# Router logits from the unnormalized stream, and other steps for the last tiles, in a two-layer trunk on 8 cores

## The chip, the cores and the metric

The kernel runs on all 8 cores of one Trainium2 chip. Each core holds 2048 of the 16384 positions, with a halo of 130 positions in front, and works without the others. The metric is the device time of the slowest core in microseconds (us), lower is better.

## The reference

```python
h = concat([meta, x], axis=1)                  # width 1024, float32
# layer 0
h = h + short_conv_mixer(rms_norm(h, conv_norm_g[0]), conv_w_in, conv_w, conv_w_out)
h = h + hierarchical_moe(rms_norm(h, ffn_norm_g[0]), ...)
# shared keys and values, then layer 1
k_band, v_band = shared_kv(h, kv_norm_g, w_kv, pos)
h = h + sliding_window_attention(rms_norm(h, attn_norm_g[0]), w_q, w_o, sinks, k_band, v_band, pos)
h = h + hierarchical_moe(rms_norm(h, ffn_norm_g[1]), ...)
h = rms_norm(h, final_norm_g)

def rms_norm(x, g): return x * rsqrt(mean(x * x) + eps) * g
def hierarchical_moe(t, ...):                  # t: tokens x 1024, already normed
    g_idx = argmax(t @ rg_w + rg_b)            # 1 of 4 groups
    top_v, top_i = top_k(expert logits of that group (t @ re_w + re_b), 2)
    # out = sum over the 2 experts of weight * (silu(t @ w_gate) * (t @ w_up)) @ w_down, width 256
```

## The kernel before, in words

Five phases follow each other, with a barrier between them: the short convolution of layer 0 with its routing, the experts of layer 0, the stream phase (expert outputs added back, keys, values, queries, attention, and the routing of layer 1), the experts of layer 1, and the final norm. The stream `h` stays in SBUF as float32, channels on partitions. Tokens go in tiles of 256 columns; the convolution has NT0 = 9 tiles (0 to 8), the routing of layer 0 the same 9 (the first of 128 tokens), that of layer 1 has 8 (d = 0 to 7, which are the stream's tiles 1 to 8).

In the convolution and in the stream every engine runs one loop over steps k, and the order in which the engines' queues are filled is written out by hand: each engine, at step k, does what the tables say and then waits on semaphores. In the convolution, step k holds the 24 input products of one (tile, channel block) pair (J_pe, L682, 72 of them), the 3-tap convolution of it on ACT and DVE (L732 to L744 on ACT; u at L808, the taps at L792, y at L820 on DVE), the sum of squares and norm of a coming tile (SQ_AT, SS_AT, RS_AT, XN_AT; L781 on DVE), and for tile t at steps OUT_AT[t] + 0 to 3 four output product groups of 16 products each (WOUT_pe, L694), added into `h` by DVE (L831). A product J(s) waits for y's copy gbs(s - 2) and for u(s - 2).

Routing tile d begins at step ROUTE_AT[d], in the stream at 8(d + 1) + 34. Its own steps are i = 0, 1, 2, ...; in layer 0 they are:
- i = 0: ACT squares the tile of h (L294, SQ_act). i = 1: PE sums the squares (L298), ACT makes rstd by Ln and Exp (L303, L305).
- i = 2, 3: DVE makes x32 = h * gain * rstd in float32, in 8 instructions (L434). i = 3, 4: ACT copies x32 to bfloat16, xnb (L350), in two halves.
- i = 5: PE makes the logits, 16 float32 products of x32 with the 36 router columns (L386; the profile counts 32). They, the transposed rows and the place counts all use PSUM bank 7, so this step waits for cnt of the tile before.
- i = 6: DVE adds the bias (L440) and picks the group (L443 to L450, the "logit group"). i = 7 and 8: the two selections (L455 to L465). PE transposes the rows of the first 128 tokens at i = 7 and of the second at i = 8 (L411); ACT copies them out (rows_act, L366).
- i = 9: ACT takes an Exp (L359). i = 10: PE counts the places (L401, L404), which waits for both row copies; DVE adds the counts (L469, L471). i = 11: POOL computes slots in 10 instructions (L501 to L510), DVE the weights (L475 to L479). i = 12: DVE writes the slots (L483, L484), POOL scatters the rows, 4 indirect DMAs (L163).

ACT takes the routing tiles in falling order within a step, the other engines in rising order. So at step 8d + 23 (i = 0 of tile d + 1, i = 8 of tile d) ACT squares tile d + 1 first and then copies the second rows of tile d.

In layer 1 the steps are the same with route = 4, lg = 5, selections 6 and 7, place = 8, slots = 9, send = 10. x32 there lies in the same memory as the x32 of keys and queries, which POOL writes (XH_pool, L1265), so both sides wait for each other. POOL also makes the bfloat16 queries' input (L1273) and half of the rotary products (L1252, L1254); the attention output products (OPROJ_pe, L1411) of stream tile ti run at steps 8 ti + 28, 29, 32, 33 in bank 5, and DVE adds them (L1577).

At a barrier DVE also makes the table of overflow blocks (overflow_dve, L545 to L567) and then clears the fourth part of the weight arena (L569). In an expert phase the units are 32 experts and the overflow blocks, whose weights POOL gathers by an indirect DMA (load_wo, into the arena or into wov), after 5 gathers of rows (load_xo).

Of the kernel before, what the change touches and what calls it, by code (L numbers as in the profile page):

```python
# [6 lines left out]
F32 = mybir.dt.float32  # L7
BF16 = mybir.dt.bfloat16
ALU = mybir.AluOpType
# [6 lines left out]
NCH = 8  # L16
# [42 lines left out]
OUT_AT = [16, 22] + [8 * t + 11 for t in range(2, NT0)]  # L59
ROUTE_AT = [20, 26] + [8 * t + 15 for t in range(2, NT0)]  # L60
# [24 lines left out]
SOFT = {"x", "win", "wout", "zero", "sc", "sd", "cp", "w", "xo", "wo", "yo", "wk", "wv", "ya", "yb", "cs", "tab", "wq", "woa", "fy"}  # L85
# [5 lines left out]
def build_program():  # L91
# [31 lines left out]
    with ExitStack() as es:  # L123
# [3 lines left out]
        def S(name):  # L127
            if name not in made:
                fresh = name.rstrip("0123456789") in SOFT or not spare
                if name.startswith(("fy", "wx")):  # L130
                    made[name] = loaded.pop()
                else:
                    made[name] = es.enter_context(nc.semaphore(name)) if fresh else spare.pop()
            return made[name]
# [166 lines left out]
        def RS_act(p, idx, rstd, bank, n):  # L301
# [9 lines left out]
        def dispatch_buffers(stack, l, x32):  # L311
# [4 lines left out]
            B["x32"] = x32  # L316
# [6 lines left out]
            B["sel"] = sb(stack, "r_sel", [128, 2, 2, 32], F32)  # L323
            B["sel1"], B["sel2"] = [B["sel"][:, :, i, :] for i in range(2)]
# [6 lines left out]
        nrv = [0]  # L331

        def dispatch_act(l, d, i, B):
# [9 lines left out]
            elif i == 1:  # L343
                act.wait_ge(S("x32"), 8 * D_)
                RS_act("R", D_, B["rstd"], g["bank"], n)
            elif i in (3, 4):
                c = 4 * i - 12
                act.wait_ge(S("rowsT"), b0)
                act.wait_ge(S("x32"), 8 * D_ + c + 4)
                nc.scalar.activation(out=B["xnb"][:, c:c + 4, :n], in_=B["x32"][:, c:c + 4, :n], func=AF.Copy).then_inc(S("xnb"), 1)  # L350
            elif i == g["top"]:
                act.wait_ge(S("gsh"), D_ + 1)
                nc.scalar.activation(out=B["gsh"][:, 0:nb, :], in_=B["gsh"][:, 0:nb, :], func=AF.Exp).then_inc(S("gex"), 1)
                rows_act(l, d, 0, B)
            elif i == g["rows"] + 1 and nb == 2:
                rows_act(l, d, 1, B)
# [11 lines left out]
        def dispatch_pe(l, d, i, B):  # L368
# [3 lines left out]
            if i == 1:  # L372
# [6 lines left out]
            elif i == g["route"]:  # L379
                pe.wait_ge(S("cnt"), D_)  # L380
                pe.wait_ge(S("lnR"), D_ + 1)
                pe.wait_ge(S("rw%d" % l), 32)
                for b in range(nb):
                    for c in range(NCH):
                        pe.wait_ge(S("x32"), 8 * D_ + c + 1)
                        mm = nc.tensor.matmul(ps[:, 3584 + 64 * b:3584 + 64 * b + 36], lhsT=B["x32"][:, c, 128 * b:128 * b + 128], rhs=B["wr"][:, c, :],  # L386
                                              start=(c == 0), stop=(c == NCH - 1))
                mm.then_inc(S("logits"), 1)
            elif i == g["rows"]:
# [5 lines left out]
            elif i == g["place"]:  # L395
# [18 lines left out]
        def dispatch_dve(l, d, i, B, gi, xk_read=0, xq_read=0):  # L414
# [12 lines left out]
            if i in (2, 3):  # L427
                dve.wait_ge(S("rsR"), D_ + 1)
                dve.wait_ge(S("logits"), D_)
                dve.wait_ge(S("xnb"), 2 * D_)  # L430
                dve.wait_ge(S("xk"), xk_read)
                dve.wait_ge(S("xq"), xq_read)
                for c in range(4 * i - 8, 4 * i - 4):
# [1432 lines left out]
```

## Time and profile before

| what | us |
|---|---|
| median of 3 runs | 1780.65 |
| lowest and highest | 1757.41, 1788.09 |
| the profiled execution, whole | 1759.29 |
| its span on core 3, the slowest | 1757.5 |
| spans of the 8 cores | 1726.7 to 1757.5 |
| PE, DVE, ACT, POOL busy on core 3 | 1257.3, 848.1, 746.4, 738.6 |

The phases on core 3 by the profile's first and last instructions: convolution to about 405, table and start of experts to about 425, experts to about 790, stream to about 1300, table to about 1320, experts to about 1655, final norm to the end. Each text below names engines as PE (TensorE), PEld (its weight loads), DVE (VectorE), ACT (ScalarE), POOL (GpSimd), SP (SyncE). L12 is line 12 of the kernel before.

### The profile page before, as it was taken

What the parts mean: (1) busy time and instruction counts of PE and PEld (TensorE: products, weight loads), DVE (VectorE), ACT (ScalarE), POOL (GpSimd) and SP (SyncE); (2) the same over time, 40 slices, a digit from 0 to 9 for tenths busy, and PEclk for the clock granted to TensorE, in tenths of its full rate; (3) what the DMA queues carried; (4) which work ended last, traced back from release to release, by engine and by line L of the source; (5) the groups of instructions that cost most, each with busy time, mean ns of one, the idle gap of its engine ahead of it and who ended that gap; (6) DMA issues with size and microseconds to landing.
All of it is one profiled execution on the core that took longest, in us unless ns stands there. A gap on an engine that the chain in (4) does not pass through costs nothing.

```text
span 1757.5 us, 34125 instructions; the slowest of 8 cores (1726.7 to 1757.5 us)
## 1 busy us (share of the span) xinstructions
PE 1257.3 (72%) x11490; PEld 964.0 (55%) x11490; DVE 848.1 (48%) x1947; ACT 746.4 (42%) x1197; POOL 738.6 (42%) x920
## 2 busy tenths in 40 slices
PE   2898899963576976872568786778726877888553
PEld 2787788853464765651335564554524655666442
DVE  2567576655222222221357778777652322322277
ACT  2454354431232432332367766666412333333253
POOL 2011423234232433314687667664242333333387
PEclk8999899976798998985778888888857999999855
DMA  9998987982799898979877544445446899999695
GB/s 167 241 149 189 163 125 125 174 144 84 165 244 228 212 255 191 223 202 200 168 137 142 112 121 99 88 85 98 106 181 146 222 248 248 248 265 254 207 316 189
DMA packets 108973, 314.60 MB, mean 179 GB/s; under 512 B 36803, under 2 KB 47427, under 8 KB 98388
## 3 DMA queue, kind: packets, MB, share of 16 engines
q0 software_dynamic: 58800, 178.10, 56.0%
q1 hardware_dynamic: 50004, 134.33, 22.4%
q8 instruction: 96, 1.57, 0.4%
q14 instruction: 73, 0.60, 0.1%
HBM read 566.13 MB, written 163.58 MB: 415 GB/s over the span
## 4 chain that ended last, share of the span: by engine, by line
PE 38%; DMA 23%; DVE 15%; issue 11%; POOL 8%; ACT 4%; DVEq 1%; POOLq 0%; ACTq 0%; SPq 0%
DMA sb_arena<-wcat,sb_o_rw 11%; PE psb L1016 9%; PE psb L682 7%; DMA sb_wov<-wcat,sb_o_rw 6%; PE psb L1040 5%; PE psb L386 4%; PE psb L1360 3%; DMA ys<-sb_yh 3%; PE psb L694 2%; PE psb L979 2%; DMA sb_arena<-w_in 2%; POOL sb_xq L1273 2%; POOL sb_y L159 1%; PE psb L1411 1%; PE psb L298 1%
## 5 line engine op out<-in xcount | busy, mean ns | idle before, releaser
L1125 DVE TENSOR_TENSOR sb_hd<-psb,sb_sil 128x256 bf16<-128x256 f32 (+1 forms) x128 | 58.6, 458 | 481.0 <-PE psb L1016 448.4
L682 PE MATMUL psb<-sb_xnA,sb_arena 128*128 128x256 bf16 (+1 forms) x1728 | 204.3, 281 | 22.5 <-DVE sb_xnA L781 12.1
L682 PEld LDWEIGHTS psb<-sb_xnA,sb_arena 128*128 128x128 bf16 x1728 | 170.1, 104 | 46.6 <-issue 23.8
L1040 PE MATMUL psb<-sb_arena,sb_hd 128*128 128x512 bf16 (+1 forms) x640 | 166.5, 391 | 0.6 <-ACT sb_yo L1087 0.3
L1016 PEld LDWEIGHTS psb<-sb_xT,sb_arena 128*128 128x128 bf16 x2048 | 144.0, 99 | 25.9 <-issue 25.2
L1016 PE MATMUL psb<-sb_xT,sb_arena 128*128 128x160 bf16 x2048 | 156.1, 236 | 0.7 <-ACT sb_sil L1073 0.7
L1083 ACT ACTIVATE sb_yh<-psb 32x1024 f32<-32x1024 f32 x64 | 64.8, 1013 | 184.2 <-PE psb L1040 171.7
L159 POOL DMA_INDIRECT sb_xo<-xs,sb_o_rx x64 | 65.8, 1028 | 183.3 <-PE psb L979 140.9
L1016 PE MATMUL psb<-sb_xU,sb_arena 128*128 128x128 bf16 x1024 | 71.7, 235 | 76.6 <-DMA sb_arena<-wcat,sb_o_rw 76.6
L1073 ACT ACTIVATE sb_sil<-psb 128x256 f32<-128x256 f32 (+1 forms) x128 | 52.6, 411 | 168.3 <-PE psb L1016 163.5
L1016 PE MATMUL psb<-sb_xU,sb_wov 128*128 128x128 bf16 x1024 | 73.3, 238 | 70.5 <-DMA sb_wov<-wcat,sb_o_rw 70.2
L1064 ACT ACTIVATE sb_xT<-psb 128x1024 bf16<-128x1024 bf16 x64 | 65.5, 1024 | 123.7 <-PE psb L979 121.0
L1016 PEld LDWEIGHTS psb<-sb_xU,sb_arena 128*128 128x128 bf16 x1024 | 66.8, 107 | 90.4 <-issue 89.4
L1016 PEld LDWEIGHTS psb<-sb_xU,sb_wov 128*128 128x128 bf16 x1024 | 68.5, 108 | 83.9 <-issue 82.4
L163 POOL DMA_INDIRECT xs<-sb_xr,sb_slot x66 | 71.0, 1076 | 86.1 <-DVE sb_slot L484 41.4
L578 POOL DMA_DIRECT2D wb<-wcat x99 | 53.3, 545 | 98.3 <-PE psb L682 98.0
L1040 PEld LDWEIGHTS psb<-sb_arena,sb_hd 128*128 128x128 bf16 (+1 forms) x640 | 54.8, 100 | 71.0 <-issue 35.2
L159 POOL DMA_INDIRECT sb_y<-ys,sb_slot x66 | 71.8, 1088 | 40.3 <-PE psb L1421 20.9
L159 POOL DMA_INDIRECT sb_wov<-wcat,sb_o_rw x32 | 32.3, 1010 | 132.9 <-PE psb L1040 112.1
L1360 PE MATMUL psb<-sb_xq,sb_arena 128*128 128x256 bf16 x512 | 70.0, 297 | 23.6 <-POOL sb_xq L1273 12.5
L163 POOL DMA_INDIRECT ys<-sb_yo,sb_o_rx x64 | 64.4, 1007 | 53.4 <-ACT sb_yo L1087 37.9
L1134 DVE COPY sb_ym<-psb 128x1024 f32<-128x1024 f32 x64 | 78.1, 1221 | 17.0 <-PE psb L1040 16.5
(209 smaller groups left out, 2877.6 us busy)
## 6 DMA issues: line engine op xcount, KB each, us to landing
wb<-wcat POOLq DMA_DIRECT2D x99, 512.0 KB, 11.2
sb_arena<-wb SPq DMA_DIRECT2D x33, 1024.0 KB
ys<-sb_ym SPq DMA_DIRECT2D x64, 512.0 KB
sb_arena<-wcat POOLq DMA_DIRECT2D x31, 1024.0 KB
sb_arena<-wb SPq DMA_DIRECT2D x33, 512.0 KB
sb_xg<-xs SPq DMA_DIRECT2D x64, 256.0 KB
sb_arena<-wcat POOLq DMA_DIRECT2D x31, 512.0 KB
xs<-sb_zrow SPq DMA_DIRECT2D x1, 10240.0 KB, 119.0
```

Of the source, the lines that this page charges most:

```text
L159: return nc.gpsimd.indirect_dma_start(out=out, out_offset=None, in_=src, in_offset=bass.IndirectOffsetOnAxis(ap=idx, axis=0), bounds_check ...
L163: return nc.gpsimd.indirect_dma_start(out=dst, out_offset=bass.IndirectOffsetOnAxis(ap=idx, axis=0), in_=src, in_offset=None, bounds_check ...
L386: mm = nc.tensor.matmul(ps[:, 3584 + 64 * b:3584 + 64 * b + 36], lhsT=B["x32"][:, c, 128 * b:128 * b + 128], rhs=B["wr"][:, c, :], start=( ...
L578: nc.gpsimd.dma_start(out=dst, in_=src).then_inc(S("cp%d%d" % (l, i % 4)), 16)
L682: mm = nc.tensor.matmul(ph(bank, half, n), lhsT=wcol(j, c, part), rhs=xn[ti % 2][:, c, :n], start=(c == 0), stop=(c == NCH - 1))
L1016: mm = nc.tensor.matmul(ps[:, bank * 512 + f * n:bank * 512 + (f + 1) * n], lhsT=w_[:, col:col + 128], rhs=x_[:, c, 0:n], start=(c == 0), ...
L1040: mm = nc.tensor.matmul(ps[0:b - a, (bank + half) * 512:(bank + half + 1) * 512], lhsT=hd[G % 2][:, f, a:b], rhs=w_[:, col:col + 512], sta ...
L1064: nc.scalar.activation(out=xT[gm(l, i) % 5][:, :, 0:128], in_=ps[:, (n % 2) * 512:(n % 2) * 512 + 512].bitcast(BF16).rearrange("p (c x) -> ...
L1083: nc.scalar.activation(out=yh[g % 2][:], in_=ps[0:T2, 3072:4096], func=AF.Copy).then_inc(S("y67"), 1)
L1125: nc.vector.tensor_tensor(out=hd[G % 2][:, :, 0:n], in0=ps[:, 1536:1536 + 2 * n].rearrange("p (f x) -> p f x", f=2), in1=sil[G % 2][:, :, ...
L1134: nc.vector.tensor_copy(out=ym[g % 2][:], in_=ps[:, 2048:3072]).then_inc(S("ymc"), 1)
L1360: mm = nc.tensor.matmul(ph(4, half, n), lhsT=w3[:, c, col + half * 128:col + half * 128 + 128], rhs=x_[:, c, :n], start=(c == 0), stop=(c ...
```

## The change

The logits are made from `h` itself and router weights that DVE multiplies by the norm gain once per layer (route_gain). Two one-row products bring rstd to the token partitions, and DVE multiplies the logits by it while it adds the bias. x32 of the routing is gone in both layers: DVE writes xnb in bfloat16 directly, and ACT's two copies fall away. The step tables change, the last tile's slots are made on DVE (slots_dve), and the clearing of the arena's fourth part moves from the barrier into the expert phase, behind the first transposed rows' copy.

```diff
-OUT_AT = [16, 22] + [8 * t + 11 for t in range(2, NT0)]
-ROUTE_AT = [20, 26] + [8 * t + 15 for t in range(2, NT0)]
+OUT_AT = [[a, a+1, a+2, a+3] for a in [16, 22] + [8*t + 11 for t in range(2, NT0-1)]] + [[8*NT0+3, 8*NT0+3, 8*NT0+4, 8*NT0+4]]
+ROUTE_AT = [20, 26] + [8 * t + 15 for t in range(2, NT0 - 1)] + [8 * NT0 + 5]
-STAGE = [dict(route=5, lg=6, top=7, rows=7, dvx=9, place=10, slots=11, send=12, bank=6),
-         dict(route=4, lg=5, top=6, rows=6, dvx=8, place=8, slots=9, send=10, bank=7)]
+STAGE = [dict(ss=2, route=4, lg=5, top=6, rows=7, dvx=8, place=9, slots=10, send=11, bank=6),
+         dict(ss=1, route=4, lg=5, top=6, rows=6, dvx=8, place=8, slots=9, send=10, bank=7)]
# dispatch_act: the squares at i = 0; RS_act at i == ss, waiting for xnb and rt; no copy of x32
# dispatch_pe, i == route:
-                pe.wait_ge(S("lnR"), D_ + 1)
+                pe.wait_ge(S("rsR"), D_ + 1)
+                pe.wait_ge(S(("hadd", "oadd")[l]), 4 * d + 4)
-                        pe.wait_ge(S("x32"), 8 * D_ + c + 1)
-                        nc.tensor.matmul(ps[:, 3584 + 64*b:...], lhsT=B["x32"][:, c, ...], rhs=B["wr"][:, c, :], ...)
+                        nc.tensor.matmul(ps[:, LOGITS + 64*b:...], lhsT=h[:, c, ...], rhs=B["wr"][:, c, :], ...)
+                for b in range(nb):
+                    mm = nc.tensor.matmul(ps[:, LOGITS+128+b:LOGITS+129+b], lhsT=B["rstd"][0:1, 128*b:128*b+128], rhs=c_one32[0:1, 0:1], ...)
# dispatch_dve, i - ss in (1, 2): xnb in two halves of 4, waiting for rsR and rowsT; i == lg:
-                nc.vector.tensor_tensor(out=T("lg"), in0=ps[...], in1=row(B["rb"][:], 36), op=ALU.add)
+                nc.vector.tensor_copy(out=T("rt"), in_=ps[:, LOGITS + 128:LOGITS + 128 + nb].unsqueeze(2)).then_inc(S("rt"), 1)
+                dve.wait_ge(S("rt"), D_ + 1)
+                for b in range(nb):
+                    mm = nc.vector.scalar_tensor_tensor(out=B["lg"][:, b, :], in0=ps[:, LOGITS + 64*b:...], scalar=B["rt"][:, b, :],
+                                                        in1=B["rb"][:], op0=ALU.mult, op1=ALU.add)
# i == place, for the last tile of a layer: slots_dve, 8 instructions, in place of POOL's 10
# overflow_dve -> moe_dve
                     XT_dve(0)
+                    dve.wait_ge(S("table"), 3 * l + 1)
+                    nc.vector.memset(arena[:, 3, :].bitcast(F32), 0.0).then_inc(S("table"), 1)
# stream
-OUT = (28, 29, 32, 33)
+OUT = [(28, 29, 32, 33)] * (NT - 2) + [(28, 29, 30, 31), (28, 28, 29, 29)]     # the last tile's odd groups in bank 4
+ROUTE_FROM = [8 * (d + 1) + 34 for d in range(NT - 3)] + [8 * (NT - 2) + 33, 8 * (NT - 1) + 32]
-                    if ti >= 5:    # in XH_pool
-                        pool.wait_ge(S("logits"), tile_id(1, ti - 5) + 1)
-                        pool.wait_ge(S("xnb"), 2 * tile_id(1, ti - 5) + 2)
```

Semaphores are also drawn from the retired ones in another order. The number of input products, output products and router products of each tile stays.

## Rows read from the trace of the kernel before

**Rows 1.** Cores: span and mean granted clock, by die.
```profile
die 0 (median of its cores): 1747.3 us, clock 0.845
die 1 (median of its cores): 1744.1 us, clock 0.846
```
**Rows 2.** Stages: length, busy us (instructions) PE, PEld, DVE, ACT, POOL; clock, DMA share, GB/s.
```profile
120.00:360.00 240.00, 216.17 (x1902) 189.67 (x1899) 159.38 (x506) 109.74 (x265) 66.46 (x120) 0.94 0.89 157
360.00:405.00 45.00, 25.37 (x178) 21.57 (x178) 22.71 (x87) 11.66 (x15) 19.35 (x38) 0.65 0.55 108
980.00:1160.00 180.00, 140.32 (x1034) 96.83 (x1033) 142.83 (x314) 118.44 (x166) 117.74 (x146) 0.87 0.50 111
```
**Rows 3.** Waits, 66 to 362 us: who waited for whom, total us, times, longest.
```profile
PE psb L298 <- ACT sb_sqR L294: 9.1, 4, 2.9
PE psb L694 <- DVE sb_y L820: 2.2, 4, 0.7
```
**Rows 4.** Timeline, convolution: start, us, engine, line, operation [idle before <-releaser].
```profile
178.82 6.32 PE L386 MATMUL psb<-sb_wr,sb_xn 128*128 128x36 f32 x32 [4.23 <-DVE sb_cnt L471]
...
206.12 1.16 PE L298 MATMUL psb<-sb_sqR,sb_onesb 128*128 128x256 bf16 x8 [3.05 <-issue]
...
207.07 4.37 PE L682 MATMUL psb<-sb_xnA,sb_arena 128*128 128x256 bf16 x24
...
320.53 1.03 PE L298 MATMUL psb<-sb_sqR,sb_onesb 128*128 128x256 bf16 x8 [1.97 <-ACT sb_sqR L294]
```
**Rows 5.** Timeline of one tile's steps, 303 to 321 us.
```profile
303.52 2.79 PE L682 MATMUL psb<-sb_xnA,sb_arena 128*128 128x256 bf16 x24
...
306.56 0.42 DVE L808 TENSOR_TENSOR sb_u<-psb,sb_gcs 128x256 f32<-128x256 f32 x1 [3.42 <-ACT sb_gcs L732]
...
309.81 0.23 DVE L440 TENSOR_TENSOR sb_r_lg<-psb,sb_rb 128x72 f32<-128x72 f32 x1
...
312.38 0.42 DVE L808 TENSOR_TENSOR sb_u<-psb,sb_gcs 128x256 f32<-128x256 f32 x1 [0.31 <-DVE sb_r_em L450]
...
315.24 0.21 DVE L455 TENSOR_REDUCE sb_r_v<-sb_r_em 128x2 f32<-128x64 f32 x1
...
317.41 0.42 DVE L808 TENSOR_TENSOR sb_u<-psb,sb_gcs 128x256 f32<-128x256 f32 x1 [0.31 <-DVE sb_r_em L461]
...
318.49 1.89 ACT L294 ACTIVATE sb_sqR<-sb_h 128x2048 bf16<-128x2048 f32 x1
...
320.29 1.00 ACT L366 ACTIVATE sb_xr<-psb 128x1024 bf16<-128x1024 bf16 x1
```
**Rows 6.** Timeline, end of the convolution.
```profile
386.69 5.41 PE L386 MATMUL psb<-sb_wr,sb_xn 128*128 128x36 f32 x24 [0.98 <-DVE sb_xn L434]
...
399.63 0.31 POOL L501 TENSOR_TENSOR sb_r_pick<-sb_r_pos,sb_cst_sb 128x64 f32<-128x64 f32 x1 [5.10 <-DVE sb_cnt L471]
...
404.46 0.29 DVE L483 TENSOR_REDUCE sb_r_sf<-sb_r_pick 128x4 f32<-128x128 f32 x1 [3.78 <-POOL sb_r_pick L510]
```
**Rows 7.** Timeline and chain, start of the experts of layer 0.
```profile
420.92 2.62 DVE sb_arena L569
423.54 0.74 DVE sb_xT L1116 x4
...
427.40 0.99 POOL L159 DMA_INDIRECT sb_arena<-wcat,sb_o_rw  x1 [0.27 <-issue]
...
434.59 0.99 POOL L159 DMA_INDIRECT sb_wov<-wcat,sb_o_rw  x1 [6.20 <-DVE sb_wov L1140]
```
**Rows 8.** Chain that ended last, end of the stream.
```profile
1270.18 0.69 DVE sb_h L1577
...
1279.25 0.50 DVE sb_arena L434
...
1279.88 7.02 PE psb L386 x32
```
**Rows 9.** Timeline, one logit group of the stream.
```profile
1000.40 4.65 DVE L448 TENSOR_TENSOR sb_r_gm<-sb_r_gm,sb_r_tm 128x8 f32<-128x8 f32 x1
```

More of the change, by code:

```diff
@@ L128, in S @@
             if name not in made:
[L129 to L133, printed above, removed]
+                pool_of = loaded if name.rstrip("0123456789") in SOFT else spare
+                made[name] = pool_of.pop() if pool_of else es.enter_context(nc.semaphore(name))
             return made[name]
@@ L342, in dispatch_act @@
                 SQ_act("R", B["sq"], t0, n, 0, NCH)
-            elif i == 1:
-                act.wait_ge(S("x32"), 8 * D_)
+            if i == g["ss"]:
+                act.wait_ge(S("xnb"), 2 * D_)
+                act.wait_ge(S("rt"), D_)
                 RS_act("R", D_, B["rstd"], g["bank"], n)
[L346 to L351, printed above, removed]
+            if i == g["top"]:
                 act.wait_ge(S("gsh"), D_ + 1)
                 nc.scalar.activation(out=B["gsh"][:, 0:nb, :], in_=B["gsh"][:, 0:nb, :], func=AF.Exp).then_inc(S("gex"), 1)
+            if i == g["rows"]:
                 rows_act(l, d, 0, B)
@@ L394, in dispatch_pe @@
                 rows_pe(l, d, 1, B)
-            elif i == g["place"]:
+            if i == g["place"]:
                 pe.wait_ge(S("xr"), b0 + nb)
@@ L412, in rows_pe, with route_gain, dispatch_dve @@
             mm.then_inc(S("rowsT"), 1)
-        def dispatch_dve(l, d, i, B, gi, xk_read=0, xq_read=0):
+        def route_gain(l, B):
+            dve.wait_ge(S("rw%d" % l), 32)
+            nc.vector.tensor_tensor(out=B["wr"][:], in0=B["wr"][:], in1=gains[:, (1, 4)[l], :].unsqueeze(2).to_broadcast([128, NCH, 36]),
+                                    op=ALU.mult).then_inc(S("rg"), 1)
+        def dispatch_dve(l, d, i, B):
             t0, n = TILES[l][d]
@@ L496, in P @@
                 pool.wait_ge(S("rp"), nrp[0])
-            if i == STAGE[l]["slots"]:
+            if i == STAGE[l]["slots"] and d < len(TILES[l]) - 1:
                 pool.wait_ge(S("cnt"), D_ + 1)
@@ L716, in conv_pe @@
                         for d in range(NT0):
-                            a = k - OUT_AT[d]
-                            if 0 <= a < 4:
-                                WOUT_pe(d, a)
+                            for a in range(4):
+                                if k == OUT_AT[d][a]:
+                                    WOUT_pe(d, a)
                         for d in range(NT0):
@@ L826, in conv_dve @@
                         for d in range(NT0):
-                            a = k - OUT_AT[d]
-                            if 0 <= a < 4:
+                            for a in range(4):
+                                if k != OUT_AT[d][a]:
+                                    continue
                                 t0, n = CONV_TILES[d]
@@ L851, in phase_conv @@
                 retire(("ssA", "lnA", "rsA"), NT0)
-                retire_loads(["x%d" % ti for ti in range(NT0)], 16)
+                retire_loads(["x%d" % ti for ti in range(NT0)] + ["win%d" % j for j in range(8)], 16)
         def phase_moe(l):
@@ L1222, in part_at, with out_bank @@
                     return [(t, k - off - 8 * t) for t in range(lo, NT) if 0 <= k - off - 8 * t < n]
-                OUT = (28, 29, 32, 33)
+                OUT = [(28, 29, 32, 33)] * (NT - 2) + [(28, 29, 30, 31), (28, 28, 29, 29)]
+                def out_bank(ti, o):
+                    return 4 if ti == NT - 1 and o % 2 else 5
                 def unit(ti, ui):
@@ L1447, in stream_pe @@
                         for o in range(4):
-                            for ti in tiles_at(k, OUT[o], 1):
-                                OPROJ_pe(ti, o)
+                            for ti in range(1, NT):
+                                if k == 8 * ti + OUT[ti][o]:
+                                    OPROJ_pe(ti, o)
                         for hf in (1, 0):
@@ L1594, in stream_dve @@
                         for o in range(4):
-                            for ti in tiles_at(k, OUT[o], 1):
-                                oadd_dve(ti, o)
+                            for ti in range(1, NT):
+                                if k == 8 * ti + OUT[ti][o]:
+                                    oadd_dve(ti, o)
                         for hf in (1, 0):
```

105 lines of the change are left out of this document (65 added, 40 removed).

## Prediction

> **What bounds the kernel now.** I read the cores first: both dies stand within 0.2% at one clock [rows 1], so core 3, the slowest, speaks for all. Then the stages. From 120 to 360 us PE is busy for 216 of 240 us and no other engine comes near [rows 2]: the convolution is PE's, and whatever makes PE wait there is paid in full. From 360 to 405 PE and DVE are each busy for about half, at a clock of 0.65 [rows 2]: a chain of dependent steps. In the stream DVE (143 of 180 us) and PE (140) share the load, with POOL and ACT at two thirds [rows 2]: many short waits, no single bound. The page's chain shows the expert phases on gathered weights and PE; the change touches only how they start. So three places matter: the waits of PE inside the convolution, the two ends (360 to 425, 1250 to 1320), and the start of each expert phase.
>
> **Part 1, the convolution's steady steps.** PE's own work stays: the same router products, plus two one-row products per tile (under 0.1 us). ACT loses two copies per tile and is not the bound. What matters is the order. Before, PE waits once per tile at the end of step 8d + 24, for the squares of tile d + 1: 9.1 us in 4 waits [rows 3]. After, that sum of squares comes one step later and waits for nothing. But the place counts of tile d move from i = 10 to i = 9, that is to just this step, and they wait for the second copied rows, which ACT makes after those same squares (ACT takes the later tile first). So the wait is exchanged for one that ends an ACT copy later.
>
> I work it out on the cycle of [rows 5]. Before, PE is free at 320.53 - 1.97 = 318.56 [rows 4]; the squares end near 320.4 and the row copy at 321.29 [rows 5]. With all else equal PE would stand from 318.56 to about 321.4, 2.9 us in place of 2.0. All else isn't equal: ACT's squares stand behind its copy of u(23), which waits for DVE at 317.41, and DVE is late there. It has been running back to back since u(21) at 306.56, ahead of which it had been idle for 3.42 us [rows 5]. After the change that idle time is filled. The router products go from step 20 to step 19, so J(21) starts at 303.52 as before, but J(20) ends only one output group earlier (16 products, two thirds of J's 2.79, so 1.86), near 301.7. DVE's step work is 3.25 (306.56 to 309.81), its logit group 2.3 (309.81 to 312.38 less 0.31 idle) [rows 5], now with two more instructions at 0.31 each (a selection is six of them in 1.86), 2.9. That ends near 307.9, and u(21) starts 1.4 late. From there the logit group's 2.3 is replaced by a selection (2.17 with its gap), so u(23) comes near 318.7, 1.3 late. PE's wait is then 2.9 + 1.3 = 4.2, against 1.97: 2.2 more per tile. It holds for d = 2 to 5, so 4 x 2.2 = 8.9 us.
>
> PE's rate then counts. After 1.97 us of idleness the next products ran at full rate; after 3.05 us the next 24 input products took 4.37 where 2.79 is usual [rows 4, 5], and that is the lower of the two clock levels (1.2 GHz for 2.4). A wait of 4.2 lies beyond it, so 1.6 us more on three tiles (the first of the four, at 206.12, is slow already): 4.8. The Trainium skill ("TensorE: Matmul & The Clock Gate", section "HAM oscillation — how this bites in real kernels") describes this: a wait that recurs between bursts of products sends the array back to half rate each time. By it all the new waits would be followed by a slow burst, which is also what the row at 206.12 shows, and the sum stays.
>
> The output groups' wait for y (2.2 us in 4 [rows 3]) goes, since DVE now makes xnb a step later than it made x32. Part 1: 8.9 + 4.8 - 2.2 = **+11.5 us**. Bounds: +1.4 (only the extra copy, 0.9 x 4, no clock, less the 2.2) and +20 (3.1 x 4 if DVE is another 0.9 later, plus 3.2 x 3 if two groups in a row run slow, less the 2.2). That slow stretches can last longer than one group is seen at 178.82, where 32 router products took 6.32 [rows 4], nearly the 7.02 of half clock [rows 8].
>
> Early tiles: the router products' wait for cnt (4.23 us [rows 4]) stands, in a step where DVE has no three norm instructions (about 0.43 each, by u's 0.42 [rows 5]) ahead of the count: **-1.3**, bounds -3 and +2.
>
> **Part 2, the end of the convolution.** The last output groups now come two per step, but PE has to run the same 64 output and 32 router products between y and the last addition, so that addition only moves out from behind a logit group: 2.3 us earlier. Then the last tile's router products wait for cnt of tile 7, by bank 7: tile 7's logits, two selections, rows and places must be through first. Counted forward with the durations above this gives a start at 384.0, an estimate. Before, the last 24 of the 32 ended at 392.1, held by x32 [rows 6]. At half clock the 32 take 7.0 [rows 8], so they end at 391.1: 1.0 earlier, of which the longer logit group takes 0.6. The slots took POOL from 399.63 to 404.46, 4.8 [rows 6]; DVE takes 8 instructions at 0.31, 2.5, but then also the weights, 4 at 0.31, which lay beside POOL's. Saved 1.1, with 0.3 on the handover. Part 2: **-2**, bounds 0 and -5.
>
> **Part 3, the start of the expert phases.** The clearing (2.62) leaves the chain ahead of the transposed rows' copy [rows 7], with a step between instructions of 0.3: 2.9 us earlier for the first expert. Who waits behind it: the gather of the first overflow weights, issued at 427.40, has five row gathers ahead of it that start when the table ends, so the clearing, done at about 424.4 after the change, is covered. The second gather follows the clearing of wov behind the first expert's product and moves with it [rows 7]. Twice, **-5.8**; bounds 0, if the weights' transfers set the pace whatever their start, and -5.8.
>
> **Part 4, the stream.** Steps stay for d = 0 to 5. DVE, the fullest engine, gets 0.6 per tile: +3.6 over six; ACT gets 2 us per tile back (two copies, by L366's 1.00 for as many elements [rows 5]), and PE no longer waits for x32. I take **+2**, bounds -6 (half of ACT's relief on the path) and +9. Logit groups of the stream run into POOL's large multiplication: one small instruction took 4.65 us [rows 9]. The Trainium skill ("SBUF — State Buffer", section "Who interferes with whom") has DVE and POOL exclude each other over one port pair, when DVE reads two tensors from SBUF and POOL reads SBUF. By that rule the new instructions, whose logits come from PSUM, are not held; if the row's price held for them too, the stream term would be nearer its +9. The router weights' multiplication, one per layer, hides behind the first loads. The waits between x32 and XH_pool go; that POOL had to wait there isn't seen.
>
> **Part 5, the end of the stream.** The last output groups come at steps 92 and 93 in two banks, ahead of tile 6's router products. The last addition, before at 1270.18, moves to about 1260 [rows 8]. Ten us aren't won, though: the squares of tile 7 are written into xnb and wait for tile 6's transposed rows, so they come only 3 to 4 us earlier. But x32 stood until 1279.25, behind the writing of tile 6's slots, which waited for POOL; the router products no longer do. By my count they start near 1274.2 instead of 1279.88 [rows 8], 5.7 earlier. Logits cost 0.6, slots give 1.1. Part 5: **-6**, bounds 0 (the last row copies wait for the scatters of tile 6 to free their buffers) and -12.
>
> **The sum**: 11.5 - 1.3 - 2 - 5.8 + 2 - 6 = -1.6 us against the profiled run's 1759.3, so 1757.7. The median of the runs shown, 1780.65, is 1.0121 times the profiled run; by that the forecast is 1779.
>
> **Rivals.**
> A, forecast: the gains of the ends are eaten by PE's place wait. 1779, chance 0.48.
> B: PE's waits vanish. If ACT's row copy comes in time (DVE catches up, since xnb spares it a step), the 9.1 and the 2.2 us are gained: -11.3 - 1.3 - 2 - 5.8 + 2 - 6 = -24.4, so 1734.9 x 1.0121 = 1756. For it: the sum of squares loses its wait for certain. Against it: the copy is behind the squares in ACT's queue. 0.17.
> C, slower: the place wait at step 8d + 24 plus the lower clock. It decides once the wait is beyond about 3 us, where the products after the row at 206.12 turned slow [rows 4]: +20, with +5 in the stream from DVE's added work, and the scatters' buffers hold back the stream's end (-1): 20 - 1.3 - 2 - 5.8 + 5 - 1 = +14.9, so 1774.2 x 1.0121 = 1796. 0.15.
> D: the change doesn't free routing from the norm. The products still stand behind rsR and cnt, and both ends stay as they are: 11.5 - 1.3 + 0 - 2.9 + 2 + 0 = +9.3 (half of part 3), so 1768.6 and 1790. 0.12.
> E: the ends give their lower bounds: 11.5 - 1.3 - 5 - 5.8 + 2 - 12 = -10.6, so 1770. 0.08.
>
> **How the numbers follow.** No change can be told from a change of 2%, 36 us here, by a measurement of this kernel. The range 1750 to 1805 takes in B and C and leaves about 1 in 10 on both sides together for their own errors. Faster by over 2% (below 1745) needs B and E together: 0.05. Slower by over 2% (above 1816) needs C at its bound: 0.04. Within: 0.91.
>
> **What would show it.** PE's waits on L298 for ACT's squares gone from the middle of the convolution, and in their place waits of the place products (L401) for L366 of 3 to 5 us, followed by slow input products: part 1. If the place products wait under 1 us, part 1 fails and B holds. The last router products starting right behind cnt at half clock: part 2. The first expert's products 3 us nearer to the table's end: part 3. The last 32 router products of the stream 5 to 6 us earlier against the last attention step: part 5. It goes wrong most easily where DVE's lateness was stepped through.

## The result, and the profile after

| what | before | after |
|---|---|---|
| median (runs) | 1769.95 (4) | 1785.7 (4) |
| lowest and highest | 1757.41, 1788.09 | 1781.72, 1789.58 |
| profiled execution, span | 1759.29, 1757.5 | 1783.98, 1781.6 |

The ratio is 1.0119, 95% interval 1.0075 to 1.0162: slower by 1.2%. The forecast of 1779, against 1780.65 for the kernel before, was the same time or a shade less, so it had the sign wrong. The range of 1750 to 1805 holds the new time.

Cores of the kernel after, by die, which answer to [rows 1]. Both dies are slower, by 16.7 and 21.3 us, at nearly the same clock:

```profile
die 0 (median of its cores): 1764.0 us, clock 0.844
die 1 (median of its cores): 1765.4 us, clock 0.842
```

The first thing to see is at the very start. Timeline of core 0 after, then, of the kernel before on core 3, the same norm (L810 after is L781 before) and the longest piece of the chain at its start:

```profile
3.43 0.59 SPq L669 DMA_DIRECT2D sb_rb<-rb  x1
...
34.84 0.46 DVE L415 TENSOR_TENSOR sb_wr<-sb_wr,sb_gains_sb 128x288 f32<-128x288 f32 x1 [28.48 <-DMA sb_rb<-rb]
...
36.57 2.21 DVE L810 SCALAR_TENSOR_TENSOR sb_xnA<-sb_h,sb_gains_sb,sb_rstdA 128x130 bf16<-128x130 f32 x8 [0.17 <-DVE sb_u L828]
```
```profile
13.86 2.21 DVE L781 SCALAR_TENSOR_TENSOR sb_xnA<-sb_h,sb_gains_sb,sb_rstdA 128x130 bf16<-128x130 f32 x8 [3.02 <-ACT sb_rstdA L305]
```
```profile
5.78 30.25 DMA sb_arena<-w_in
```

The router weights' multiplication (L415) takes 0.46 us, but it is DVE's first instruction after the constants, and the last of its transfers (rb, issued at 3.4 beside the input weights) lands 31.3 us later on this core. DVE waits 28.5 us with the first tile's norm behind it. The kernel before waited for input weights until 36 us anyway, but had its first norm and products done by then.

In the steady convolution the squares' wait is gone and the place wait is there, as forecast. Waits of PE from 66 to 380 us, then the timeline of one tile, both core 0, to be held against [rows 3] and [rows 4, 5]:

```profile
PE psb L400 <- ACT sb_xr L362: 16.2, 5, 4.0
PE psb L410 <- ACT sb_xr L362: 4.3, 5, 2.1
```
```profile
293.16 1.89 ACT L291 ACTIVATE sb_sqR<-sb_h 128x2048 bf16<-128x2048 f32 x1
...
294.96 1.00 ACT L362 ACTIVATE sb_xr<-psb 128x1024 bf16<-128x1024 bf16 x1
...
296.21 0.18 PE L400 MATMUL psb<-sb_r_selb,sb_triu 128*128 128x32 bf16 x1 [3.44 <-ACT sb_xr L362]
...
296.33 4.14 PE L711 MATMUL psb<-sb_xnA,sb_arena 128*128 128x256 bf16 x24
```

The place products wait 3.44 us for the row copy behind the squares, and the next 24 input products take 4.14 in place of 2.79 (granted clock 0.65 from 296.3 to 300.4, 1.00 in the wait). The one-row products, which the forecast put at under 0.1 us, stand in each tile as here on core 5, behind the router products:

```profile
270.11 3.66 PE L382 MATMUL psb<-sb_wr,sb_h 128*128 128x36 f32 x32
273.70 0.60 PE L385 MATMUL psb<-sb_cst_sb,sb_rstdR 1*128 1x1 f32 x4
```

End of the convolution (core 0), which answers to [rows 6]. At the lower rate (granted clock 0.50) the four records take 1.01. DVE's slots take from 417.30 to 418.98, 1.7 us, where 4.8 passed between POOL's first instruction and DVE's L483; the weights, which ran beside POOL's work, now follow on DVE:

```profile
401.35 7.01 PE L382 MATMUL psb<-sb_wr,sb_h 128*128 128x36 f32 x32 [0.98 <-DVE sb_cnt L477]
...
408.29 1.01 PE L385 MATMUL psb<-sb_cst_sb,sb_rstdR 1*128 1x1 f32 x4
...
417.30 0.23 DVE L502 TENSOR_TENSOR sb_r_pick<-sb_r_pos,sb_cst_sb 128x64 f32<-128x64 f32 x1 [0.17 <-DVE sb_cnt L477]
...
418.69 0.29 DVE L514 TENSOR_TENSOR sb_r_pick<-sb_r_sel,sb_r_val 128x128 f32<-128x128 f32 x1
```

Start of the experts, chain of core 0, against [rows 7]: the table's last write is followed by the transposed rows' copy at once, with no clearing between:

```profile
435.71 0.06 DVE sb_o_rw L598
...
435.88 0.15 DVE sb_xT L1147
...
436.92 1.01 PE psb L1010 x8
```

End of the stream, chain of core 0, against [rows 8]. The routing's squares of tile 7 now stand behind the landing of scattered rows: ACT's row copies of tile 6, ahead of them in its queue, wait until the scatters of tile 5 free their buffers:

```profile
1299.11 9.12 DMA xs<-sb_xr,sb_slot
...
1309.23 1.91 ACT sb_xnb L291
...
1314.47 7.01 PE psb L382 x32
```

To see where the time went I read the same marks from every core's trace and took the mean of the eight (us). In the convolution the router products now stand one step earlier against the input products (route=4 for 5), so there the marks are the input products of a fixed step: step 45 is behind the router products of tile 3 in both kernels, step 69 behind those of tile 6. In the stream "tile 5" is routing tile d = 5, whose router products stand at the same step in both.

| stretch, mean of 8 cores | before | after | change | forecast |
|---|---|---|---|---|
| first input product | 15.9 | 34.6 | +18.7 | 0 |
| input products of step 45 start | 224.9 | 232.3 | +7.4 | +0.4 |
| steps 45 to 69, 3 tiles | 113.0 | 122.3 | +9.3 | +9.8 |
| step 69 to last slots of layer 0 | 64.9 | 62.4 | -2.5 | -2.0 |
| last slots to first expert product, layer 0 | 20.2 | 17.3 | -2.9 | -2.9 |
| experts to first value product | 401.2 | 400.6 | -0.6 | 0 |
| first value product to router products of tile 5 | 404.8 | 414.9 | +10.1 | +2 |
| from there to last slots of layer 1 | 69.9 | 67.3 | -2.6 | -6 |
| last slots to first expert product, layer 1 | 19.7 | 16.8 | -2.9 | -2.9 |
| rest | 426.1 | 428.2 | +2.1 | 0 |
| sum without the first line | | | +17.4 | -1.6 |

(Of part 1's +11.5 the share of tile 2, 2.2 less 0.5, lies ahead of step 45, with the early tiles' -1.3; the other 9.8 lies behind it.) Two lines are far off: the early part, in which 7 us too many are left of a loss of 18.7 at the start, and the stream.

### The profile page after: what moved, and what is told of

It is laid out like the page before. It is cut to its first block, busy times and chain, and to the rows that moved or that the text cites. A ratio compares the mean times of both kernels' runs of the same rounds, so it can differ in the third digit from the quotient of the medians.

```text
span 1781.6 us, 34114 instructions; the slowest of 8 cores (1736.7 to 1781.6 us)
## 1 busy us (share of the span) xinstructions
PE 1275.0 (72%) x11556; PEld 982.0 (55%) x11556; DVE 861.2 (48%) x1998; ACT 714.8 (40%) x1163; POOL 733.8 (41%) x900
## 4 chain that ended last, share of the span: by engine, by line
PE 41%; DMA 22%; DVE 14%; issue 10%; POOL 8%; ACT 3%; DVEq 1%; POOLq 0%; SPq 0%; ACTq 0%
DMA sb_wov<-wcat,sb_o_rw 11%; PE psb L1047 10%; PE psb L711 7%; DMA sb_arena<-wcat,sb_o_rw 6%; PE psb L1071 6%; PE psb L1395 4%; PE psb L382 4%; PE psb L1010 2%; PE psb L723 2%; POOL sb_xq L1308 2%; DMA sb_rb<-rb 2%; PE psb L295 2%; POOL sb_y L156 2%; DMA sb_y<-ys,sb_slot 2%; POOL sb_ob L1713 1%
## 5 line engine op out<-in xcount | busy, mean ns | idle before, releaser
L1156 DVE TENSOR_TENSOR sb_hd<-psb,sb_sil 128x256 bf16<-128x256 f32 (+1 forms) x128 | 58.6, 458 | 467.3 <-PE psb L1047 465.3
L1047 PE MATMUL psb<-sb_xU,sb_wov 128*128 128x128 bf16 x1024 | 79.9, 250 | 68.7 <-DMA sb_wov<-wcat,sb_o_rw 68.7
L1047 PEld LDWEIGHTS psb<-sb_xU,sb_wov 128*128 128x128 bf16 x1024 | 75.1, 115 | 82.4 <-issue 81.3
L1095 ACT ACTIVATE sb_xT<-psb 128x1024 bf16<-128x1024 bf16 x64 | 65.6, 1024 | 115.4 <-PE psb L1010 115.4
L1395 PE MATMUL psb<-sb_xq,sb_arena 128*128 128x256 bf16 x512 | 74.5, 309 | 23.8 <-POOL sb_xq L1308 14.1
L160 POOL DMA_INDIRECT ys<-sb_yo,sb_o_rx x64 | 64.5, 1008 | 56.7 <-ACT sb_yo L1118 37.6
## 6 DMA issues: line engine op xcount, KB each, us to landing
sb_arena<-wb SPq DMA_DIRECT2D x33, 1024.0 KB, 17.4
```

The costliest lines, as they stand in the source:

```text
L160: return nc.gpsimd.indirect_dma_start(out=dst, out_offset=bass.IndirectOffsetOnAxis(ap=idx, axis=0), in_=src, in_offset=None, bounds_check ...
L1047: mm = nc.tensor.matmul(ps[:, bank * 512 + f * n:bank * 512 + (f + 1) * n], lhsT=w_[:, col:col + 128], rhs=x_[:, c, 0:n], start=(c == 0), ...
L1095: nc.scalar.activation(out=xT[gm(l, i) % 5][:, :, 0:128], in_=ps[:, (n % 2) * 512:(n % 2) * 512 + 512].bitcast(BF16).rearrange("p (c x) -> ...
L1156: nc.vector.tensor_tensor(out=hd[G % 2][:, :, 0:n], in0=ps[:, 1536:1536 + 2 * n].rearrange("p (f x) -> p f x", f=2), in1=sil[G % 2][:, :, ...
L1395: mm = nc.tensor.matmul(ph(4, half, n), lhsT=w3[:, c, col + half * 128:col + half * 128 + 128], rhs=x_[:, c, :n], start=(c == 0), stop=(c ...
```

## The experiments

The kernels ran in three sets, each beside the kernel before on the same chip; chips differ (the kernel before had medians of 1784.09, 1764.23 and 1774.27), and the experts of layer 0 alone, whose products no edit touches, take from 356.3 to 365.9 us, so I read the ratio and the stretches of the traces, not the times. Each trace is one execution. "Tile" is the distance between the router products of two tiles, from tile 3 to tile 6; the other marks are those of the table above.

| kernel | ratio to before, 95% | step 45 starts | tile | step 69 to slots | stream to tile 5 | tile 5 to slots |
|---|---|---|---|---|---|---|
| before | 1 | 224.9 | 37.7 | 64.9 | 404.8 | 69.9 |
| after | 1.0119 (1.0075 to 1.0162) | 232.3 | 40.8 | 62.4 | 414.9 | 67.3 |
| gain_later | 1.0012 (0.9972 to 1.0052) | 225.3 | 41.1 | 62.3 | 415.0 | 67.2 |
| place_late | 1.0138 (1.0033 to 1.0242) | 238.7 | 38.7 | 60.7 | 414.6 | 67.1 |
| gain_later_place_late | 0.9988 (0.9949 to 1.0027) | 225.6 | 39.0 | 61.2 | 413.7 | 67.0 |
| one_row_x3 | 1.0343 (1.0269 to 1.0417) | 244.3 | 44.6 | 67.0 | 424.8 | 70.5 |
| conv_new_stream_old | 0.9965 (0.9936 to 0.9994) | 224.4 | 39.1 | 61.4 | 404.7 | 68.2 |
| no_one_row | 0.9919 (0.9878 to 0.9960) | 218.9 | 37.7 | 58.6 | 410.2 | 65.6 |
| logits_x2 | 1.0108 (1.0057 to 1.0159) | 224.6 | 40.4 | 63.9 | 422.8 | 68.5 |
| tail_old | 1.0004 (0.9975 to 1.0032) | 224.2 | 39.3 | 61.1 | 411.7 | 65.6 |
| rows_first | none | 227.3 | 39.8 | 59.8 | 414.4 | 67.5 |
| routing_first_on_act | 0.9936 (0.9911 to 0.9961) | 224.7 | 38.7 | 59.7 | 404.9 | 68.5 |
| before_plus_ends | 0.9931 (0.9873 to 0.9990) | 225.4 | 37.6 | 62.6 | 401.9 | 67.5 |

The code up to tile 5 of the stream is the same in before and before_plus_ends, and yet that stretch took 404.8 and 401.9; elsewhere equal code agrees better (404.7 and 404.9, 414.9 and 415.0). A difference of 2 to 3 us there is near the spread.

**gain_later.**

```diff
                     dve.wait_ge(S("cw"), 16)
-                    route_gain(0, B)
...
                     for k in range(STEPS):
+                        if k == 10:
+                            route_gain(0, B)
```


> The changed kernel with one edit: layer 0's route_gain is issued by DVE at step 10 of the convolution instead of ahead of the first tile's norm. Theory S (the start is paid): the wait for the router weights' transfer (28.5 us on DVE, first norm at 36.6 instead of 13.9) leaves the path; the input weights' transfers hide about the first 11 us of it, the rest, mean 8 us over the cores, is paid by the end. Expected: first input product near 16 us on every core, router products of tile 0 near 113, those of tile 3 near 215 (mean of the cores 223.6 in the changed kernel), total 7 to 9 us less than the changed kernel, ratio to the kernel before near 1.007. Rival R (absorbed): the 9 us that tile 3 had already regained show that a late start costs nothing: tile 3 stays within 2 us of 223.6, total within 2 us, ratio 1.012.

The first norm is back at 14.04 and the first product at 16.3. The router products of tile 3 come at 216.2, 7.4 us earlier than after (223.6), and layer 0's slots end 6.4 earlier (410.6 for 417.0). So R falls, and S holds for the stretches. The ratio falls from 1.0119 to 1.0012, further than the 1.007 that S expected: the difference is 1.1% with an interval of 0.5 to 1.7, and 7 us are 0.4%. The two kernels ran in different sets. Within one set, place_late and gain_later_place_late (below) differ by this edit alone: there step 45 comes 13.1 us later with the early multiplication (first product at 40.4 for 16.6), and the ratios are 1.0138 and 0.9988. DVE's first norm, on core 6:

```profile
14.04 2.21 DVE L810 SCALAR_TENSOR_TENSOR sb_xnA<-sb_h,sb_gains_sb,sb_rstdA 128x130 bf16<-128x130 f32 x8 [3.02 <-ACT sb_rstdA L302]
```

The kernel after says the same by itself: its cores differ in this wait, core 6 having its first product at 26.7 and core 0 at 38.9, and their last router products come at 390.4 and 401.3. Of 12.2 us of difference 10.9 are left at the end (1.3 lay between these cores before). Against the kernel before, nothing is gained up to here once the start is mended: the router products of tile 3 come 5.2 earlier (216.2 for 221.4), but only because they now stand one step earlier, and the input products of step 45 come 0.4 later.

**place_late, and both together.** Tiles 2 to 6 take their places at step 10 again.

```diff
+        def stage(l, d):
+            return dict(STAGE[0], place=10, slots=11, send=12) if l == 0 and d in range(2, NT0 - 2) else STAGE[l]
```


> The changed kernel with place, slots and send of tiles 2 to 6 of layer 0 one step later (10, 11, 12, as in the kernel before). Theory P (the place wait is the steady cost): PE's wait for the second row copy (3.4 us per tile) and the half rate input products behind it (1.4) go and nothing takes their place: the distance between the router products of two tiles falls from 40.8 (mean of tiles 3 to 6) to 36, below the 37.7 of the kernel before, since the squares' and y's waits are gone too. 5 tiles by 4.8: 22 to 24 us less, ratio near 0.999. Rival Q (DVE is next): DVE, late by its logit group, holds u and so the input products, and half of it comes back: distance 38 to 39, 8 to 12 us less, ratio near 1.006.

> Both edits together. If they are independent parts of the convolution (theories S and P), the sum: 30 us less than the changed kernel, ratio near 0.994, last router products of layer 0 near 375 (mean of the cores 404.9 in the changed kernel, 389.8 before). If the convolution's transfers or the copied weights set the pace instead, less than the sum: ratio 1.000 or above.

The tile shrinks by 2.1 us, not by 4.8: rival Q in size. Its ratio, 1.0138, is no better than the change's; in this run the router weights came later still. Together the two edits give 0.9988, which can't be told from the kernel before, and not the 0.994 of the sum. But it isn't DVE that took the rest, as rival Q has it: between the router products of tiles 3 and 6 no core's PE waits for DVE. Waits of PE on core 5, from 66 to 362 us, with both edits:

```profile
PE psb L295 <- ACT sb_rstdR L300: 6.9, 4, 2.5
PE psb L403 <- ACT sb_xr L365: 6.5, 4, 4.0
```

The next tile's sum of squares waits for the Ln of the routing's sum: both use PSUM bank 6, and the change put them in neighbouring steps (8d + 25 and 8d + 26). Means of the cores per tile: place wait 3.4 to 0.8, bank wait 0 to 1.1.

**rows_first and routing_first_on_act** move ACT's work instead.

```diff
-                        for d in reversed(range(NT0)):
+                        for d in range(NT0):
```


> The run with the later gain (places still at step 9), with ACT taking the routing tiles in rising order, so that the second row copy of tile d runs ahead of the squares of tile d + 1. Theory P2 (the place wait is made by ACT's order): PE's wait at the places falls from 3.4 us to about 1.5 and the input products behind it run at full rate again; the squares are not missed, being needed a step later; distance between the router products of two tiles 41.1 falls to 38 to 39. Rival: the wait goes to the squares' sum or to the first norm's squares behind it, distance above 40.

The mean place wait falls from 3.4 to 1.6 us per tile as expected, and the input products behind it lose their slow bursts, but 0.6 comes back at the sum of squares. The tile is 39.8 by the router products, 1.3 shorter and less than forecast, and 39.0 by the input products of steps 45 to 69, 2.0 shorter. So ACT's order makes the larger part of the place wait. (rows_first has no ratio; its row rests on one trace.) In the second kernel the routing loop of ACT also stands ahead of the squares of the coming tile:

> The run with new convolution and old stream, with ACT's routing steps of the convolution moved ahead of its squares of the coming tile and in rising order. Theory L (what took the place wait's place in the convolution is PE waiting 1.6 to 2.0 us for the Ln of the routing's norm, which stands behind ACT's squares of the coming tile, since both sums use bank 6): the distance falls from 39.1 to 37 to 37.5, 10 us less in all, ratio near 0.991. Rival: the squares of the coming tile are late in their turn and hold the next tile's norm, distance 39 or more, ratio 0.996 or above.

Here the place wait is gone and the tile is 38.7 for 39.1. Waits of PE on core 5, from 66 to 362 us, in conv_new_stream_old (first line) and in this run:

```profile
PE psb L295 <- ACT sb_rstdR L300: 7.0, 4, 2.5
...
PE psb L295 <- ACT sb_rstdR L300: 4.1, 3, 2.1
PE psb L295 <- ACT sb_sqR L291: 3.4, 4, 1.5
PE psb L295 <- ACT sb_xnA L291: 3.4, 5, 0.7
```

By the means of the cores the wait for the Ln falls from 1.1 to 0.7 per tile, as theory L has it, but 0.6 comes for the routing's squares and 0.5 for those of the coming tile, which is the rival's mechanism. The forecast of 37 to 37.5 is missed for that reason. Sums in separate banks were not tried, as no bank was free.

**one_row_x3 and no_one_row** triple and remove the products that bring rstd to the token partitions.

```diff
-                for b in range(nb):
+                for b in [b_ for _ in range(3) for b_ in range(nb)]:
                     mm = nc.tensor.matmul(ps[:, LOGITS + 128 + b:LOGITS + 129 + b], lhsT=B["rstd"][0:1, ...], rhs=c_one32[0:1, 0:1], ...)
```


> The changed kernel with the two one-row products (rstd to the token partitions) issued three times per tile in both layers, so two costs of them more. Theory T (they are on PE's path, about 0.5 us per tile in the convolution, where rows show x4 in 0.60, and 0.6 to 1.2 in the stream): 2 x (9 x 0.55 + 8 x 0.9) = 24 us more, of it 10 in the convolution, ratio near 1.025, and the changed kernel then owes 12 us to them. Rival U (hidden in the stream, where PE waits anyway): only the convolution's 10 us more, ratio near 1.018; stream distances unchanged within 0.3 us per tile.

> The run with the later gain and the later places, without the two one-row products in both layers; DVE copies ones in place of the transposed rstd, so the logits are not scaled by the norm (a few tokens may go to another expert). Theory T: each set costs 0.6 us on PE in the convolution and about 0.9 in the stream, as the tripled products show (stream +11.2 for two sets in 7 tiles): conv 4 to 5 less, stream 5 to 6 less, ratio 0.993. Rival U (PE's waits grow by what the products leave, since DVE's attention steps end later anyway): under 3 us less in all, ratio 0.997 to 0.999.

Tripled, the ratio is 1.0343, where T expected 1.025; part of the rest is that the router weights came later here too (first product at 40.0). Two more sets cost the stream 13.1 us and each convolution tile 3.8, over their own 1.94. Timeline of core 5 of one_row_x3, and the stretch of the one-row products by engine (length, busy us of PE, PEld, DVE, ACT and POOL, clock, DMA share, GB/s):

```profile
280.17 2.54 PE L385 MATMUL psb<-sb_cst_sb,sb_rstdR 1*128 1x1 f32 x12
282.65 5.01 PE L711 MATMUL psb<-sb_xnA,sb_arena 128*128 128x256 bf16 x24
```
```profile
280.00:282.60 2.60, 2.60 (x15) 2.56 (x14) 0.00 (x0) 0.00 (x0) 0.72 (x2) 0.58 1.51 302
```

The granted clock, 1.00 until 280, is 0.58 in the stretch of the one-row products, though PE never stood idle in it, and the next input products run in 5.01. It isn't this tile alone: of the 40 groups of input products that follow the router products of tiles 2 to 6 on the eight cores, 29 ran at full rate in the kernel after, 10 to 18 in the other runs with one set, and 1 in one_row_x3. But a slow group there needs no one-row products: in the kernel before 24 of 40 are slow, and in no_one_row 19.

Removed, against gain_later_place_late, the whole convolution with its slots ends 12.8 us earlier (390.5 for 403.3) and the stream is 4.9 shorter: 17.7 us for work that the forecast put at "under 0.1" per tile. (The two ran on different chips; tail_old, on the chip of no_one_row and with the same convolution as gain_later_place_late, ends its slots at 402.5.) Theory T holds in the stream and underrates the convolution, where each tile pays 1.2 and not 0.55. On the path between router products and the next input products the set takes 0.64 (4.13 for 3.49, core 5); the rest goes with slower input products (their records sum to 161.6 for 159.1 us over three tiles) and with the ends, where all of PE runs at the lower rate.

The Trainium skill ("TensorE: Matmul & The Clock Gate", section "LDWEIGHTS (loading the stationary operand)") says that a weight load is paid by its columns and not by its rows. One row of 128 columns then costs as much as a full block. The trace agrees: on core 5 of the kernel after, from 264 to 310 us, the mean load of a one-row product takes 185 ns and that of a router product, of 128 rows, 192:

```profile
L382 PEld LDWEIGHTS psb<-sb_wr,sb_h 128*128 128x128 f32 x32 | 3.7, 192 | 0.0
...
L385 PEld LDWEIGHTS psb<-sb_cst_sb,sb_rstdR 1*128 1x128 f32 x4 | 0.5, 185 | 0.0
```

On PE's path a one-row record costs more than a router record: 0.64 us for four is 160 ns each, against 114 (3.66 / 32). Why it is more is not shown.

**logits_x2** issues the copy of rstd and the two scaled additions twice.

```diff
+                V(nc.vector.tensor_copy(out=T("v1"), in_=ps[:, LOGITS + 128:LOGITS + 128 + nb].unsqueeze(2)))
+                for b in range(nb):
+                    V(nc.vector.scalar_tensor_tensor(out=B["lg"][:, b, :], in0=ps[...], scalar=B["rt"][:, b, :], in1=B["rb"][:], op0=ALU.mult, op1=ALU.add))
```


> The run with the later gain and the later places, with the change's three DVE instructions ahead of the logit group (copy of rstd, two scaled additions) issued twice, the first time with a wait behind each: 0.9 us more on DVE per tile in both layers. Theory V: DVE's time counts in full in the stream: 7 us more there in 8 tiles, and 0 to 4 in the convolution; ratio near 1.004. Rival X: DVE's extra time fits into its waits (62 of 256 us idle in the stream): under 2 us more, ratio 0.999.

V holds and more: 0.9 us more per tile makes the stream longer by 10.6 in 8 tiles (1.5 us for each us of DVE), the convolution's tile by 1.4 (by the input products 2.1), and the ratio 1.0108 for 0.9988 (each against the kernel before on its own chip).

**conv_new_stream_old** gives layer 1 its x32, ACT copies, single bias addition and old steps back, and keeps DVE's slots.

```diff
+            if l == 1 and i in (3, 4):
+                act.wait_ge(S("x32"), 8 * d + c + 4)
+                nc.scalar.activation(out=B["xnb"][:, c:c + 4, :n], in_=B["x32"][:, c:c + 4, :n], func=AF.Copy).then_inc(S("xnb"), 1)
...
+                for b in range(nb if l == 0 else 0):     # no one-row products
```


> Layer 0 as in the run with the later gain and the later places, but layer 1's routing and last steps as in the kernel before: x32 in float32 by DVE, ACT's two copies, no one-row products, one bias instruction, old OUT and ROUTE_FROM, XH_pool's waits. Theory V (the stream's slowdown is made of the added PE and DVE instructions on its cycle): from the first value product to the end of the last router products 461.6 us as in the kernel before, against 469 in all runs with the new stream; slots 1 us later again. 8 less, ratio near 0.994. Rival W (the stream is slower because of something carried over from layer 0, transfers or copied weights): the length stays at 469 or grows, ratio 0.999 or above.

The stream to tile 5 is 404.7, that of the kernel before to 0.1 us. W falls: the slowdown lies in layer 1's own edits. This run takes all of them back at once, so that it is PE's and DVE's added instructions, as V says, rests on one_row_x3 and logits_x2, which add 9.9 and 9.1 us to this stretch. The ratio of 0.9965 is above the 0.994 expected, in one interval with it.

**tail_old** gives only the last steps back.

```diff
-                ROUTE_FROM = [8 * (d + 1) + 34 for d in range(NT - 3)] + [8 * (NT - 2) + 33, 8 * (NT - 1) + 32]
+                ROUTE_FROM = [8 * (d + 1) + 34 for d in range(NT - 1)]
-                OUT = [(28, 29, 32, 33)] * (NT - 2) + [(28, 29, 30, 31), (28, 28, 29, 29)]
+                OUT = [(28, 29, 32, 33)] * NT
```


> The run with the later gain and the later places, with the stream's OUT, output bank and ROUTE_FROM as in the kernel before (the last tiles' slots still on DVE). Theory E (the moved steps gain at the end): from the end of the last attention product to the last router product 40 us again in place of 38, R1 of the last tile 3 to 5 us later, ratio 1.001 to 1.002. Rival Y (the moved steps only shift work in front of the last attention steps: the last attention product came 10.9 us later against the first value product, and the router products of tile 5 and 6 too): no difference or less time, ratio 0.997 to 0.999.

Rival Y: with the old steps the stream is 3.4 us shorter (477.3 for 480.7 to the last slots), little more than the spread of such a stretch. The ratios (1.0004 and 0.9988) can't tell the two. The chain of core 3 of tail_old, ahead of the last router products:

```profile
1273.79 0.23 DVE sb_r_selb L473
...
1274.30 1.90 ACT sb_xnb L291
...
1279.53 7.01 PE psb L385 x32
```

The squares follow the last selection; no scatter is in this chain, as there is in that of the kernel after. This is so on every core: ahead of the last router products a landing of scattered rows is in the chain of all eight cores of the kernel after and of gain_later_place_late, 8.8 to 10.4 us long, and in none of tail_old or of the kernel before. The routing of tile 6, which comes a step earlier, meets row buffers that the scatters of tile 5 still hold.

**before_plus_ends** is the kernel before with two parts of the change: the moved clearing, and slots_dve for the last tile of each layer.

```diff
-            nc.vector.memset(arena[:, 3, :].bitcast(F32), 0.0).then_inc(S("table"), 1)     # overflow_dve
...
                     XT_dve(0)
+                    nc.vector.memset(arena[:, 3, :].bitcast(F32), 0.0).then_inc(S("table"), 1)
```


> The kernel before with two parts of the change only: the clearing of the arena's fourth part behind the first transposed rows' copy, and the last tile's slots of each layer on DVE. If these are worth what the traces of all runs with the change show: 2 x 3.3 for the clearing and 2 x 1.0 to 2.0 for the slots, 9 to 10 us less, ratio 0.995. Rival (the experts' transfers set the pace whatever their start, so that the experts' phase grows by as much): ratio 1.000, time from first expert product to last down product 2 to 3 us longer.

Ratio 0.9931 (0.9873 to 0.9990), near the 0.995 expected. From the last slots to the first expert product 2.9 us are gained in layer 0 and 3.3 in layer 1, and step 69 or tile 5 to slots is 2.3 to 2.4 shorter. From the first expert product to the last down product the experts take 358.6 us for 357.2 and 323.9 for 322.0, so the rival may take back a part; between two chips this isn't told apart. With routing_first_on_act (0.9936) and conv_new_stream_old (0.9965) it is one of three versions whose interval lies below 1, none of them 2% faster; no_one_row is lower still, but leaves rstd out of the logits.

## Why the prediction was wrong

**The failed step is a sentence of part 4**: "The router weights' multiplication, one per layer, hides behind the first loads". I had priced the instruction (it is 0.46 us) and not what is queued behind its wait. Of 18.7 us at the first product some 11 hide behind the input weights' loads, and 7.4 are left at tile 3, 10.1 on core 0, the slowest, at the last router products (401.4 for 391.3). The ratio fell by more when this was mended, 1.1% with an interval of 0.5 to 1.7; what lies beyond 0.4 to 0.6% isn't explained by the traces.

**The second failed step is "plus two one-row products per tile (under 0.1 us)".** Measured by removal: 12.8 us in the convolution and 4.9 in the stream. I priced them by their one column of output.

**Part 1, steady steps: right, for the larger part.** The squares' wait went, the place wait came at 3.4 us per tile (4.2 forecast, 2.9 without DVE's lateness), and a slow group behind it. Per tile 3.1 more against 3.3. But the match hides errors that cancel: the waits on PE rose by 1.4 per tile, where 1.7 was forecast (2.2 less 0.5 for y), the input products by 1.0, where 1.6 was forecast (a tile's groups already held 0.4 slow ones before, and 1.0 after), and the one-row products' 0.6 fills the gap.

**Part 1, early tiles, and part 2.** With the start mended step 45 comes 0.4 later, as forecast, -1.3 for the early tiles and +1.7 for tile 2 together; the two weren't told apart. Part 2 (-2): from the last input product to the slots -0.9 (51.3 to 50.4), inside its bounds; another 1.6 was gained just ahead of it, where the last input products no longer start slow, and this wasn't forecast.

**Part 3** (-5.8) was exact, -2.9 twice.

**Part 4, the stream**: +2 with bounds -6 and +9; measured +10.1 to tile 5. Removal of the one-row products takes back 3.5 to that point, the old last steps 2.0, both near the spread. DVE's additions were put in one to one, and each us there costs 1.5; 0.6 us in five or six tiles makes about 5, an estimate. ACT's relief is not to be seen on the path; what each of the rest is worth was not separated.

**Part 5** (-6) was wrong in its cause: -2.6 was measured, and the slots on DVE alone give 2.4 (before_plus_ends), so the earlier steps and the router products' freedom from x32 gave next to nothing. The bound I had named, row copies that wait for scatters, is the case, if with tile 6's copies and tile 5's scatters, and it wasn't the forecast.

Of the rivals none was it. C, slower by place wait and clock, had the sign and two of the terms, but it held the stream's price at +5 and didn't know the start. Its 1796 lies 10 us above the new median, and that it lies near is in part luck, as it left the start and the one-row products out.

## What to carry to other kernels

Price an added instruction by what it waits for and what is queued behind it, not by its duration: an instruction of 0.46 us cost 7 to 10, and 13 where its transfer came later. Price a matrix product by its weight load, however few its rows and columns. When a dependence is cut, look which buffer or bank the earlier work now meets: here a place wait became a bank wait, and earlier router steps ran into scatters. Compare two schedules by marks that stand at the same step in both: the router products of tile 3 seemed to gain 5.2 us and had only changed their place in the order.

## What the runs showed of the hardware

After 2.54 us of one-row products without a pause, in which the granted clock was 0.58, the following input products took 5.01 us in place of 2.79; with the set tripled 39 of 40 such groups were slow, with one set 11 to 30, without it 19 to 24. A transfer of 18 KB, issued at 3.4 us beside 6 MB of input weights, landed 19 to 36 us later, differently on each core and run. With DVE waiting for it, the cores' last router products of layer 0 start between 390.4 and 402.9; in the kernel before it was 378.8 to 383.8.
